# Eight heads' input projection as three one-pass products of split operands, with the heads' results kept in memory and the gates made in the step

## What was changed

Six edits in one.

1. `hT` and the head's weights `W` become pairs of `float32r` tiles (`hT_hi`, `hT_lo`, `Whi`, `Wlo`), and `project` makes 24 one-pass calls in the place of 8 float32 calls.
2. `hT` is split in `norm_gate_phase`: ScalarE writes the transposes into `hTf`, copies them into `hT_hi`; VectorE makes `hT_lo` (`low`). `xb` lies in the space of `W`.
3. `W` is a single float32 buffer. The next head's weights are loaded during a head, and split in pieces of 128 x 512: ScalarE makes two high parts at the end of each of steps 2 to 5, VectorE two low parts in each of steps 3 to 6. Head 0 is split at the end of `norm_gate_phase`, after the second block's own work.
4. The heads' results and gates no longer stay in SBUF: each step writes both into `hg` (two buffers), and SyncE stores them to `hg_d`, 128 KB a step. ScalarE waits for the store of two steps earlier before it writes the gate.
5. The gate is finished in the step: SiLU by ScalarE for group B; for group A tanh of half the value by ScalarE, and one more VectorE instruction (times 0.5, plus 0.5).
6. `output_phase` loses the 18 sigmoid and SiLU instructions and loads each block's results and gates from `hg_d`, 1 MB a block into three buffers. The modulation's weight buffer gets space of its own.

```diff
@@ class Mix
+    def split_hi(self, act, hd, k):
+        if k == 0:
+            act.wait_ge(self.w_in, 16 * (hd + 1))
+        act.activation(self.Whi[hd % 2][:, k, :], self.W[:, k, :], ACT.Copy).then_inc(self.w_hi, 1)
+    def split_lo(self, dve, hd, k):
+        dve.wait_ge(self.w_hi, KC * hd + k + 1)
+        dve.tensor_tensor(self.Wlo[hd % 2][:, k, :], self.W[:, k, :], self.Whi[hd % 2][:, k, :].bitcast(F32), ALU.subtract
+                          ).then_inc(self.w_lo, 1)
@@ norm_gate_phase: copy_hT
+                if b >= 2:
+                    act.wait_ge(gate_done, b - 1)
+                    act.wait_ge(lo_done, b - 1)
                 for i in range(2):
-                    cp = act.activation(hT[:, 4 * i:4 * i + 4, b * P:(b + 1) * P], hold[b % 2][i][:, :, :], ACT.Copy)
+                    cp = act.activation(hTf[:, b % 2, 4 * i:4 * i + 4, :], hold[b % 2][i][:, :, :], ACT.Copy)
                 cp.then_inc(hT_done, 1)
+                act.wait_ge(hT_done, b + 1)
+                act.activation(hT_hi[:, :, b * P:(b + 1) * P], hTf[:, b % 2, :, :], ACT.Copy).then_inc(hi_done, 1)
...
@@ norm_gate_phase: VectorE, behind block b
+                    if b >= 2:
+                        low(b - 2)
                     if b - 1 in IN_NORM:
                         md.take(dve, IN_NORM[b - 1], mod_bank(IN_NORM[b - 1]))
+                low(NB - 2)
+                low(NB - 1)
@@ norm_gate_phase: second block
-                for hd in range(2):
-                    mix.load_head(sp, a, hd)
+                mix.load_head(sp, a, 0)
...
+                for k in range(KC):
+                    mix.split_hi(act, 0, k)
...
+                for k in range(KC):
+                    mix.split_lo(dve, 0, k)
@@ heads_phase: SyncE
-                if hd >= 2:
-                    sp.wait_ge(z_done, NB * (hd - 1))
-                    sp.wait_ge(z_taken, NB * (hd - 1))
-                    mix.load_head(sp, a, hd)
+                if hd + 1 < 2 * H:
+                    mix.load_head(sp, a, hd + 1)
...
+                for b in range(NB):
+                    n = NB * hd + b
+                    sp.wait_ge(gate_ready, n + 1)
+                    sp.wait_ge(c_ready, n + 1)
+                    sp.dma_start(hg_d[b * P:(b + 1) * P, hd, :, :], hg[:, n % 2, :, :]).then_inc(hg_st[n % 2], 16)
@@ heads_phase: TensorE, project
                 for k in range(KC):
-                    mm = pe.matmul(zps[n % 2][:, :, :], hT[:, k, b * P:(b + 1) * P],
-                                   W[:, hd % 2, k, :, :], start=(k == 0), stop=(k == KC - 1))
+                    for i, (x, w) in enumerate(((mix.hT_hi, mix.Whi), (mix.hT_hi, mix.Wlo), (mix.hT_lo, mix.Whi))):
+                        mm = pe.matmul(flat(zps[n % 2]), x[:, k, cols], w[hd % 2][:, k, :],
+                                       start=(k == 0 and i == 0), stop=(k == KC - 1 and i == 2))
@@ heads_phase: ScalarE
-                act.activation(gB[:, b, hd * DH:(hd + 1) * DH], zc[:, pb, 2 * DH:3 * DH], ACT.Copy)
+                if n >= 2:
+                    act.wait_ge(hg_st[pb], 16 * (n // 2))
+                if grp:
+                    act.activation(hg[:, pb, 1, :], zc[:, pb, 2 * DH:3 * DH], ACT.Silu).then_inc(gate_ready, 1)
+                else:
+                    act.activation(hg[:, pb, 1, :], zc[:, pb, 2 * DH:3 * DH], ACT.Tanh, scale=0.5).then_inc(gate_ready, 1)
...
+                if b in SPLITS and hd + 1 < 2 * H:
+                    if b == 2 and hd:
+                        act.wait_ge(z_done, NB * hd)
+                    for k in SPLITS[b]:
+                        mix.split_hi(act, hd + 1, k)
@@ heads_phase: VectorE
+                if b - 1 in SPLITS and hd + 1 < 2 * H:
+                    for k in SPLITS[b - 1]:
+                        mix.split_lo(dve, hd + 1, k)
                 dve.wait_ge(s_done, n + 1)
...
+                    dve.tensor_scalar(hg[:, pb, 1, :], hg[:, pb, 1, :], 0.5, 0.5, ALU.mult, ALU.add)
@@ output_phase: SyncE
             sp.dma_start(hg[:, :], a["head_g"][0].partition_broadcast(P)).then_inc(hg_in, 16)
+            load_block(0)
             sp.dma_start(wo[:, :, :], a["w_out"]).then_inc(w_in_, 16)
+            load_block(1)
...
+                if b + 2 < NB:
+                    load_block(b + 2)
@@ output_phase: ScalarE
-            for b in range(NB):
-                act.activation(gB[:, b, 0:MW], gB[:, b, 0:MW], ACT.Sigmoid)
-            for b in range(NB):
-                act.activation(gB[:, b, MW:D], gB[:, b, MW:D], ACT.Silu).then_inc(sig_ready, 1)
```

More of the change, by code:

```diff
@@ L316, in sb, with parts @@
             return ctx.enter_context(nc.sbuf_tensor(name, shape, F32))
-        self.hT = sb("hT", [P, KC, NTOK])
+        def parts(name, shape):
+            return ctx.enter_context(nc.sbuf_tensor(name, shape, F32R))
+        self.hT_hi, self.hT_lo = parts("hT_hi", [P, KC, NTOK]), parts("hT_lo", [P, KC, NTOK])
         self.tab = sb("tab", [P, NCONST - NKEEP])
@@ L348, in norm_gate_phase @@
     ident = const("ident")
-    hT, tab, G, decS = mix.hT, mix.tab, mix.G, mix.decS
+    hT_hi, hT_lo, tab, G, decS = mix.hT_hi, mix.hT_lo, mix.tab, mix.G, mix.decS
     with ExitStack() as ctx:
@@ L439, in stats, with low @@
                     dve.tensor_scalar(mv[:, b % 2, 1:2], mv[:, b % 2, 1:2], LN_EPS, None, ALU.add).then_inc(var_ready, 1)
+                def low(b):
+                    cols = slice(b * P, (b + 1) * P)
+                    dve.wait_ge(hi_done, b + 1)
+                    dve.tensor_tensor(hT_lo[:, :, cols], hTf[:, b % 2, :, :], hT_hi[:, :, cols].bitcast(F32), ALU.subtract
+                                      ).then_inc(lo_done, 1)
                 stats(0)
@@ L620, in _, with heads_phase @@
                 own.link(dve.tensor_copy(decS[:, :, :].rearrange("p b h -> p (b h)"), yps))
-def heads_phase(nc, a, o, sem, ones, const, mix, hB, gB):
+                for k in range(KC):
+                    mix.split_lo(dve, 0, k)
+def heads_phase(nc, a, o, sem, ones, const, mix, hg_d):
     _, _, C_p, n_p, _, S_p, C_s, n_s, _, S_s = o
     ident = const("ident")
-    hT, G, decS, table = mix.hT, mix.G, mix.decS, mix.table
+    G, decS, table = mix.G, mix.decS, mix.table
+    SPLITS = {2: (0, 1), 3: (2, 3), 4: (4, 5), 5: (6, 7)}
     VW = DH + 1
@@ L634, in heads_phase @@
         zps, qk_ps, m_ps, s_ps, in_ps, xo_ps, kv_ps = mixer_banks(nc, c2)
-        W, bh, w_in_ = mix.W, mix.bh, mix.w_in
+        bh = mix.bh
+        for parts, name in ((mix.Whi, "Whi1"), (mix.Wlo, "Wlo1")):
+            parts.append(c2.enter_context(nc.sbuf_tensor(name, [P, KC, 4 * DH], F32R)))
+        hg = sb2("hg_r", [P, 2, 2, DH])
+        gate_ready, hg_st = sem("c_gate"), [sem(f"c_hg{i}") for i in range(2)]
         zc = sb2("zc", [P, 2, 4 * DH + 1])
@@ L694, in _ @@
                                  allow_slow_non_contiguous=True).then_inc(cs_in[hh], 16)
+                for b in range(NB):
[3 more added lines that the diff above has]
+                    sp.dma_start(hg_d[b * P:(b + 1) * P, hd, :, :], hg[:, n % 2, :, :]).then_inc(hg_st[n % 2], 16)
+            for i in range(2):
+                sp.wait_ge(hg_st[i], 16 * len(range(i, len(STEPS), 2)))
         @block.gpsimd
@@ L893, in output_phase @@
         g1, sc2, sh2 = sb("g1", [P, D]), sb("sc2", [P, D]), sb("sh2", [P, D])
+        hgb = sb("hgb", [P, 3, NH, 2, DH])
+        blk_in = [sem(f"d_hb{i}") for i in range(3)]
         xb = sb("xo_x", [P, 2, D])
```

82 lines of the change are left out of this document (47 added, 35 removed).

## The computation

```python
h = layer_norm(x) * (1.0 + sc1) + sh1
z = h @ w_in + b_in                      # 1024 -> 4096 + 8 columns
mq, mk, mv, mo, mi, mf, rq, rk, rv, rg = split_in(z)
# group A: mLSTM, 4 heads of 128, result h_a ; group B: retention, 4 heads of 128, result h_b
out_a = head_norm(h_a) * sigmoid(mo)
out_b = head_norm(h_b) * silu(rg)
mix   = (concat([out_a, out_b]) * head_g) @ w_out
x     = layer_norm(ALPHA * x + g1 * mix, ln1_g, ln1_b)
```

## Where the time went without the edit

| | |
|---|---|
| time, median of three runs | 3847.54 us (3840.75 to 3852.04) |
| the profiled execution, time | 3849.61 us |
| its span in the trace | 3847.5 us |
| heads' stage in it | about 192 to 880 us |
| output stage in it | about 881 to 1089 us |
| engines' busy share of the span | PE 85%, DVE 75%, POOL 50%, ACT 26% |

### Its profile

The page is one execution under the profiler, slowest core; times in us unless marked ns, Lnnn a source line. Parts: engine busy times, 40 slices in busy tenths (PEclk is TensorE's granted clock), DMA queues, the critical chain, the costliest instruction groups (busy, mean ns, idle before and its releaser), DMA issues. The chain is left out here.

```text
span 3847.5 us, 46642 instructions
## 1 busy us (share of the span) xinstructions
PE 3286.7 (85%) x16901; PEld 2614.7 (68%) x16901; DVE 2902.7 (75%) x5947; ACT 994.7 (26%) x1965; POOL 1940.7 (50%) x1666
## 2 busy tenths in 40 slices
PE   6799999996958788774999999999999999999981
PEld 2255554443357787763888888888888888888771
DVE  3323333335928888887999999999989999999986
ACT  1011111112105676673222222222222222222220
POOL 0000000001105788786776676767777676776750
PEclk7899999998979899886999999999999999999996
DMA  6311111104241343347999999999999999999973
GB/s 227 135 35 44 42 37 37 37 7 150 102 144 30 76 93 77 68 88 248 367 369 364 366 365 359 368 374 370 365 370 362 371 371 365 367 361 371 363 300 142
DMA packets 419727, 874.31 MB, mean 227 GB/s; under 512 B 195154, under 2 KB 207826, under 8 KB 418218
## 3 DMA queue, kind: packets, MB, share of 16 engines
q0 software_dynamic: 153392, 556.05, 38.2%
q1 hardware_dynamic: 266106, 315.28, 25.2%
HBM read 808.07 MB, written 63.15 MB: 226 GB/s over the span
## 5 line engine op out<-in xcount | busy, mean ns | idle before, releaser
L1566 POOL DMA_INDIRECT ring<-in_expert_u,experts x512 | 726.0, 1418 | 278.0 <-issue 130.1
L1566 POOL DMA_INDIRECT ring<-in_expert_v,experts x512 | 685.0, 1338 | 289.8 <-DVE acc L1694 148.3
L1694 DVE SCALAR_TENSOR_TENSOR acc<-ring,wgt,acc 128x1024 f32<-128x1024 f32 x508 | 651.1, 1282 | 23.7 <-DVE acc L1694 0.5
L1685 DVE CUSTOM_DVE_ANT_1 ring<-ring,h2T 128x1024 f32<-128x1024 f32 x512 | 608.9, 1218 | 32.8 <-DMA ring<-in_expert_u,experts 32.2
L1328 POOL TENSOR_SCALAR hotJ<-cst,pickT 128x128 f32<-128x128 f32 x560 | 468.2, 854 | 187.8 <-ACT pickT L1316 101.7
L730 PE MATMUL z<-W,hT 128*128 128x512 f32 x1152 | 508.6, 595 | 4.3 <-POOL zc L700 4.3
L1582 PE MATMUL a<-h2T_hi,uhi 128*128 128x320 f32 x2048 | 353.4, 316 | 105.7 <-ACT w L1651 53.7
L1582 PEld LDWEIGHTS a<-h2T_hi,uhi 128*128 128x128 f32 x2048 | 319.2, 192 | 118.6 <-issue 60.9
L730 PEld LDWEIGHTS z<-W,hT 128*128 128x128 f32 x1152 | 214.4, 191 | 247.4 <-issue 243.0
L1604 PE MATMUL v<-vhi,whi 128*128 128x512 f32 x768 | 305.2, 397 | 74.6 <-DVE vlo L1708 67.8
L1582 PE MATMUL a<-h2T_lo,uhi 128*128 128x320 f32 x2048 | 354.4, 317 | 0.0
(11 more groups left out here) (288 smaller groups left out, 5166.8 us busy)
## 6 DMA issues: line engine op xcount, KB each, us to landing
ub<-in_expert_uT SPq DMA_DIRECT2D x128, 512.0 KB, 6.9
vf<-in_expert_v SPq DMA_DIRECT2D x128, 512.0 KB, 9.9
weight_d<-stage SPq DMA_DIRECT2D x10, 4096.0 KB, 20.8
wt<-weight_d SPq DMA_DIRECT2D x128, 320.0 KB, 8.1
hB<-in_w_ada SPq DMA_DIRECT2D x10, 2048.0 KB
W<-in_w_heads SPq DMA_DIRECT2D x8, 2048.0 KB, 9.4
wq<-in_w_pq SPq DMA_DIRECT2D x4, 2048.0 KB, 20.4
ring<-in_expert_u,experts POOLq DMA_INDIRECT x512, 7.4
```

The lines of the kernel that those rows point to most:

```text
L1566: pool.indirect_dma_start(ring[:, r, :], None, table, bass.IndirectOffsetOnAxis(experts[:, gb, k % SLOTS:k % SLOTS + 1], 0)).then_inc(land ...
L1685: dve.tensor_tensor_reduce(u, u, h2, 1.0, 0.0, ALU.mult, ALU.add, dots[:, k:k + 1]).then_inc(used, 1)
L1694: dve.scalar_tensor_tensor(dst, src, wk, dst, ALU.mult, ALU.add).then_inc(used, 1)
```

## Expected

TensorE alone was taken to set the heads' step time. Terms -102.9 + 1 + 1.3 + 2.4 - 3.7 = -101.9 us from the 3847.5 us span gave 3747.7; with the median 2.1 us lower, 3746 us, range 3734 to 3772.

## On the chip

The kernel now needs 2.4% less time.

The changed kernel took 3754.22 us, the median of four runs (3750.01 to 3764.2), beside 3849.79 us for the kernel before in the same series: a ratio of 0.9759, interval 0.9733 to 0.9785. The forecast was 3746 us with a range of 3734 to 3772: the sign and the range held, the likeliest value was 8 to 15 us too low. The profiled executions differ by less than the medians, 3762.0 us against 3847.5 us of span, so the heads' stage is read by itself.

What follows compares the result with a forecast made beforehand.

Steps and rivals of the forecast that it cites:

- The projection: Heads' stage: 24 one-pass calls replace 16 passes, 5.44 us a step instead of 6.87, 102.9 us less over 72 steps.
- the price of a pass: Projection: 0.2267 us per one-pass product of 512 columns at full clock, read from the expert stage.
- The rival of the store: ScalarE's gate waits for the store of step n - 2, late at head starts: 3757 to 3788 us, chance 9%.
- 5.7 us remain for the states: Argument against a late store: gate comes some 17 us after W's issue, leaving 5.7 us after the biases' 11.3 us.
- Head borders: Heads' stage: seven borders between heads at 0 to 1 us each, taken as 1 us more in all.
- Norm stage: Norm and gates' stage: VectorE's nine low parts of h, mostly covered by waits, cost 1.3 us, ends 0 and 11.
- Head 0's split: End of the norm and gates' stage: eight low parts of W end that stage about 2.4 us later.
- The stage's beginning: Sign of a right forecast: the heads' stage begins about 4 us later.
- VectorE's low parts in the heads: Group A steps: two low parts of 512 columns, 0.68 us each, cost nothing, with 1.9 us to spare on VectorE.
- Output: Output stage start: the 11.36 us root wait goes, weight wo is late next; first product 3.7 us earlier.
- Tables: Rival: tanh and exponential share no table in 36 group A steps, 46 us more, 3792 us; chance 6%.
- Clock: Rival: TensorE's clock falls to the low level in the heads' stage, up to 243 us cost, 4092 us; chance 3%.

Runs made afterwards that it cites:

- e5: Changed kernel with its projection put back to eight float32 products, low-part products left out, all else kept: 3841.28 us, ratio 1.0008 to the kernel before.
- e11: Changed kernel with four result buffers and an unused strip of 384 bytes a partition behind the tiles of h: 3741.92 us.
- e2: Changed kernel with four buffers for the heads' results instead of two, so the gate waits for the store of step n - 4: 3744.77 us.
- e1: The changed kernel measured again, unaltered, in another series: 3761.47 us, ratio 0.98 to the kernel before.
- e9: Changed kernel, two buffers, states' sums loaded and stored as 512-byte rows instead of 4-byte pieces, sums not used or updated: 3749.74 us.
- e8: Changed kernel with the mLSTM gate made by ScalarE's sigmoid in place of tanh and a VectorE instruction: 3791.98 us.
- e12: Changed kernel with four result buffers and an unused strip of 128 bytes a partition behind the tiles of h: 3741.74 us.
- e6: Changed kernel making only the product of the two high parts, 8 passes a step, splits kept: 3642.54 us.
- e3: Changed kernel with the load of the states' sums (4-byte pieces) issued by GpSimd instead of SyncE: 3759.02 us.
- e4: Changed kernel with the heads' stores issued by GpSimd on a queue of their own, SyncE keeping the loads: 3753.5 us.

## Review

### Why the prediction was right, and which terms were off

**The projection** (forecast -102.9 us). The form, its one pass, the clock and TensorE as the bound were right; e5 shows that nothing else gives the gain. The step that failed is the price of a pass, 0.2267 us, taken from another stage on the same kind of tile. It is 0.2325 us here, since h and W lie otherwise to each other than the expert stage's operands. e11 against e2 gives that 7.6 us in the stage. Beyond it the first pass of a step costs 0.32 us, which the small products nearly give back (1.98 for 2.05), and a mean of 0.228 for 0.2267 remains in e11: there the early passes of the step above, 427.86 to 430.62, are 0.230 us apart, and the later ones, 430.62 to 432.89, 0.227. What holds the early ones up was not tried; in e11's first two projections, beside which VectorE has almost no work, 36 intervals from 195.50 to 203.66 are 0.2267 us each, so it is something in the steps that run beside other work.

**The rival of the store** (9%) is what the forecast left out. It came about at four heads, with a wait on ScalarE of 3.3 to 8.3 us, and cost the stage 8.1 us (after against e2) to 11.0 us (e1 against e2); the sign that the prediction had named for it, ScalarE idle ahead of the gate with a DMA as its end, is there. Its price of "2 us late at each of seven heads", 3760 us, is about what e1 measured, 3761.47, and the second series lies in that rival's band; that agreement is luck, since the store cost less than those 14 us and the spacing made up the rest. The reasoning against it, that 5.7 us remain for the states, took `W` as landed after 9.4 us, the median of eight loads, where at head 1 it took 14.0, and the states as bytes. As pieces of 4 bytes the sums hold up the other transfers (e9), and their landing was not read.

The sum of the stage: 101.9 forecast, 83.6 found, 18.3 missing: 8.1 the store, 7.6 the placing, 2.6 the rest (e11 against before is -99.3). The medians miss by 8 and 15 us only; the stages behind it, which differ by 20 us from one execution to the next, are a likely reason, not a shown one.

**Other terms.** Head borders, +1: TensorE waits 3.9 us for `rot`, of which 3.1 stood before too. Norm stage, +1.3: from the stage's first table load to the three of the earlier trace rows it is 87.23 us after and 86.60 before, +0.6. Head 0's split, +2.4: 2.5 us measured. The stage's beginning itself, forecast about 4 us later, can't tell: against 192.52 it is 194.14 in the profiled execution, and 196.84 in e1 and 190.62 in e5, which change nothing ahead of it. VectorE's low parts in the heads: hidden, as counted. Output, -3.7: the size was right (-4.1) by luck, and the reason wrong. Not `wo` is late next but block 0's own way: `hgb` lands, VectorE's first statistics stand at 805.75 after 13.45 us of waiting, the root's table load at 808.15 is now on the path, and the product comes at 816.61; `wo`, issued at 799.78, landed after 15.7 us, 1.1 us earlier. **Tables**: no load between exponential and tanh, as the Trainium skill, "ScalarE: Activation LUTs", section "Table sets: the hidden batching unit", lists tanh with the exponential; the same list has sigmoid in another set, and e8 paid 36 times for that, 41 us against the 46 of the rival. **Clock**: 0.98 over the heads' stage. It is 0.50 at the stage's start and behind its last waits, as before the change, and fell once in between, behind the 4.61 us for which TensorE waited; that is part of the store's price. The shorter step alone brought no fall (e2, e9, e11 and e12 hold 1.00 in between); the step of e6, with 8 passes and TensorE's waits, did (0.88).

### What to carry to other kernels

A price taken from a row of another stage holds for the operands of that row: look at where the build puts the two operands of a TensorE stream, and try a strip of 128 bytes between them, which costs 128 bytes a partition and gave 1.8% of the projection's time here. Where a change makes a step shorter, or makes somebody wait for a store, read the busy share of the DMA engines beside their GB/s at that moment: full engines at 17 GB/s went with small pieces here; neither another queue nor another issuing engine took the waits away (e3, e4), larger pieces and more buffers did (e9, e2). Count with a wait of TensorE also the slower clock behind it, if it is long: 4.61 us of waiting cost 1.7 us more. And check a forecast by its stage, since stages that the change doesn't touch can move the whole time by more than the terms in question.

### What the hardware showed that was not expected

- The spacing of one-pass products of 512 columns depends on how the two operands lie to each other in the partition: 0.2325 us where the distance is 128 bytes more than a multiple of 512, 0.228 where it is a multiple of 512 or 256 more (e11, e12), at the same granted clock of 1.00.
- With a load and a store of 4 KB in 4-byte pieces under way, the 16 DMA engines are taken for some 6 us at 17 GB/s, rows of 512 bytes beside them take 0.4 us each instead of 0.03, and a store of 128 KB lands after 16 to 19 us, whether SyncE or GpSimd issues the load (e3) or the store (e4). In rows of 512 bytes none of it shows (e9).
- An issue on SyncE's queue behind 2 MB of `W` was held over 6 us, whatever the size of its pieces (6.42 us with 4 bytes, 6.08 us with 512).
- A wait of 4.61 us in a stage in which TensorE is otherwise busy brought its granted clock from 1.00 to 0.50 for some 6 us.
